# Raw residual rows transposed with their norm factor applied after the projection, and the two score maps of a head issued as one burst

**Profiler page.** The page is one execution under the profiler, slowest core; times in us unless marked ns, Lnnn a source line. Parts: engine busy times, 40 slices in busy tenths (PEclk is TensorE's granted clock), DMA queues, the critical chain, the costliest instruction groups (busy, mean ns, idle before and its releaser), DMA issues.

```text
span 1346.3 us, 18059 instructions
## 1 busy us (share of the span) xinstructions
PE 1281.0 (95%) x7793; PEld 751.6 (56%) x7793; DVE 492.5 (37%) x982; ACT 313.0 (23%) x506; POOL 74.1 (6%) x59
## 2 busy tenths in 40 slices
PE   6999999999999999999989999989999999998997
PEld 5889996444444444344368899954444444444432
DVE  6967674121112111121189676742111211111111
ACT  5556542101001100000155555321100010000001
POOL 1410003000000000000024000120000000000000
PEclk9999998999999999999989999989999999999999
DMA  8543549999999999999935335699999999999995
GB/s 247 200 175 126 188 180 402 428 427 427 428 426 427 427 427 427 428 428 425 410 129 188 125 126 188 254 416 427 427 428 427 428 427 426 427 427 427 428 423 233
DMA packets 67017, 465.67 MB, mean 346 GB/s; under 512 B 11090, under 2 KB 12148, under 8 KB 39284
## 3 DMA queue, kind: packets, MB, share of 16 engines
q1 hardware_dynamic: 66000, 464.15, 83.8%
q10 hardware_dynamic: 932, 0.28, 0.1%
HBM read 463.37 MB, written 1.05 MB: 345 GB/s over the span
## 4 chain that ended last, share of the span: by engine, by line
PE 77%; DMA 19%; DVE 2%; issue 1%; ACT 0%; DVEq 0%; POOL 0%; SPq 0%; ACTq 0%
PE ps L1578 35%; DMA ring<-in_w_exp_gate_dram 8%; PE ps L1313 8%; PE ps L1327 8%; DMA ring<-in_w_exp_up_dram 8%; PE ps L1329 8%; PE ps L1328 8%; PE ps L1675 3%; DMA vq<-in_w_exp_gate_dram 2%; PE ps L1648 2%; PE ps L1635 1%; DMA ring<-in_w_in_dram 1%; PE ps L1471 1%; PE ps L1408 1%; PE ps L1553 0%
## 5 line engine op out<-in xcount | busy, mean ns | idle before, releaser
L1578 PE MATMUL ps<-ring,qkd 128*64 128x512 f32 x1216 | 346.6, 602 | 15.3 <-DMA ring<-in_w_exp_gate_dram 7.2
L1578 PEld LDWEIGHTS ps<-ring,qkd 128*64 128x64 f32 x1216 | 110.2, 138 | 161.0 <-issue 160.7
L1327 PE MATMUL ps<-ring_split 128*128 128x256 f32 (+1 forms) x448 | 153.6, 343 | 3.1 <-DVE ring_split L843 2.7
L1578 PE MATMUL ps<-ring,qkT 128*64 128x512 f32 x512 | 155.8, 595 | 0.0
L1329 PE MATMUL ps<-ring_split 128*128 128x256 f32 (+1 forms) x448 | 148.1, 331 | 0.0
L1328 PE MATMUL ps<-ring_split 128*128 128x256 f32 (+1 forms) x448 | 148.0, 330 | 0.0
L828 DVE TENSOR_TENSOR ring_split<-ring,ring_split 128x2048 fp32r<-128x2048 f32 (+1 forms) x62 | 127.7, 2083 | 7.1 <-ACT ring_split L607 7.1
L1201 DVE SCALAR_TENSOR_TENSOR qkT_split<-ps,slot_gate,qkd_split 128x512 fp32r<-128x512 f32 x64 | 48.1, 751 | 207.9 <-ACT qkd_split L735 207.9
L1167 DVE TENSOR_TENSOR pick<-slot_no,place 128x128 bf16<-128x128 f32 x64 | 15.8, 288 | 253.1 <-PE ps L1313 253.0
L607 ACT ACTIVATE ring_split<-ring 128x2048 fp32r<-128x2048 f32 (+1 forms) x60 | 106.1, 1794 | 6.1 <-DMA ring<-in_w_in_dram 6.1
L1183 DVE SCALAR_TENSOR_TENSOR qkT<-ps,slot_rstd,qkT 128x512 f32<-128x512 f32 x32 | 36.2, 1130 | 193.5 <-PE ps L1578 193.5
(11 more groups left out here) (261 smaller groups left out, 1803.3 us busy)
## 6 DMA issues: line engine op xcount, KB each, us to landing
ring<-in_w_exp_down_dram SPq DMA_DIRECT2D x40, 2048.0 KB, 30.9
ring<-in_w_exp_gate_dram SPq DMA_DIRECT2D x38, 2048.0 KB, 25.9
ring<-in_w_exp_up_dram SPq DMA_DIRECT2D x38, 2048.0 KB, 32.7
ring<-in_w_in_dram SPq DMA_DIRECT2D x19, 2048.0 KB, 8.9
qkT<-in_w_exp_gate_dram SPq DMA_DIRECT2D x8, 2048.0 KB, 27.2
vq<-in_w_exp_up_dram SPq DMA_DIRECT2D x8, 2048.0 KB, 24.4
gT<-in_w_exp_up_dram SPq DMA_DIRECT2D x6, 2048.0 KB, 22.2
xr_hT<-in_w_exp_up_dram SPq DMA_DIRECT2D x6, 2048.0 KB, 27.3
```

What stands on the lines that cost most here:

```text
L1327: mm(out_ap, a_hi, b_hi, start=(i == 0), stop=False)
L1578: last = mm(ps[half, bank, :], a[:, half], b[e], start=(i == 0), stop=(i == len(parts) - 1))
```

**Old kernel.**

| what | value |
|---|---|
| time, median of 3 | 1347.88 us |
| profiled execution | 1348.07 us, span 1346.3 us |
| TensorE matmul busy | 1281.0 us (95%) |
| VectorE busy | 492.5 us (37%) |
| ScalarE busy | 313.0 us (23%) |
| share of the chain that ended last | PE 77%, DMA 19%, DVE 2%, issue 1% |

**Task.**

```python
for l in range(DEPTH):                                   # DEPTH 2, x (1, 256, 1024) float32
    h = rms_norm(x, ln1_g[l])
    proj = h @ w_in[l]
    qa, ka, va, qf, kf, vf, fz, gz = jnp.split(proj, split_points, axis=-1)
    qa = partial_rotary(rms_norm(split_heads(qa, 8), q_norm_diff_g[l]), cos, sin)   # 2 maps of each of 4 heads
    ka = partial_rotary(rms_norm(split_heads(ka, 8), k_norm_diff_g[l]), cos, sin)
    va = split_heads(va, 4)
    oa = causal_block_attention(qa, ka, jnp.concatenate([va, va], axis=1))
    oa = oa[:, :4] - lam * oa[:, 4:]
    oa = rms_norm(oa, subln_g[l]) * (1.0 - lambda_init)
    ya = merge_heads(oa) @ w_diff_out[l]
    qf = rms_norm(split_heads(qf, 8), q_norm_fox_g[l])
    kf = rms_norm(split_heads(kf, 8), k_norm_fox_g[l])
    log_f = jax.nn.log_sigmoid(fz + b_forget[l])
    cum = jnp.cumsum(log_f, axis=1).transpose(0, 2, 1)
    of = causal_block_attention(qf, kf, split_heads(vf, 8), cum, -cum)
    yf = merge_heads(of) @ w_fox_out[l]
    g_a, g_f = jnp.split(jax.nn.sigmoid(gz), 2, axis=-1)
    x = x + (g_a * ya + g_f * yf) @ w_o[l]
    h2 = rms_norm(x, ln2_g[l])
    # top-1 of 4 groups, top-2 of its 8 SwiGLU experts; all 32 experts' weights are read
    x = x + hierarchical_moe(h2, w_rg, b_rg, w_re, b_re, w_gate, w_up, w_down)
```

**Change tried.** The residual rows are transposed without the norm's factor. The factor goes into the copies of the token-major projections out of PSUM (ScalarE, a scale for each partition), and, for the outputs that lie transposed (forget logits and gates), into a row: VectorE makes a diagonal matrix of the factors, TensorE multiplies it by ones, VectorE copies the row out of PSUM and multiplies each gate piece by it, and ScalarE's tanh then works in place. In layer 1 VectorE does the mean squares after the splits of the first two chunks. Q and K of the differential heads are written with the two maps of a head side by side, so that one lies in rows 0 to 63 and the other in rows 64 to 127; the four score products of a head are issued together, after the gate piece of the even step (before it at step 0). The first weight chunk is split in quarters. The first product of the output branch takes all its high heads before its low heads. The code for more tokens than an expert's capacity holds, which the profile before does not show as run, is rewritten as one loop.

```diff
@@ -223,6 +223,9 @@
         gain2 = sb("gain2", [P, L, KD])
         qk_gain = sb("qk_gain", [P, 4, L, HD])
 
+        rstd_row = hT[:, 3, :]
+        rstd_diag = pT[:, :, :].rearrange("p a b -> p (a b)")[:, 4 * TT * 8 * HALF:4 * TT * 8 * HALF + TT * P].rearrange(
+            "p (t s) -> p t s", t=TT)
         lam_v = hT[:, 0:2, :].rearrange("p c t -> p (c t)").rearrange("p (i l d) -> p i l d", i=4, l=L)
         lam_p = hT[:, 2, :].rearrange("p (i l d) -> p i l d", i=2, l=L)
         lam_s = sb("lam_s", [P, 2, L])
...
@@ -618,8 +624,8 @@
                         last = act.activation(h_hi[:, c, :], ps[:, b, (c % 2) * T:(c % 2 + 1) * T], ACT.Copy,
                                               scale=gains[:, bass.ds(l * KD + c, 1)])
                     last.then_inc(h_hi_ready, 1)
-                if l == 0:
-                    split_hi(0, 2, 2)
+                for q in range(2 if l else 0, QUARTERS):
+                    split_hi(0, q, 1)
                 split_hi(1, 0, 2)
                 split_hi(1, 2, 2)
                 act.wait_ge(params_in, 16 * PARAMS)
@@ -640,12 +646,15 @@
                         act.wait_ge(tok_psum, l * 12 + 2 * j + t + 1)
                         src = ps[:, token_bank(j, t), :]
                         if j < 2:
-                            dst = qk_diff[:, j, t, :]
+                            dst = qk_diff[:, j, t, :].rearrange("p (b a d) -> p a b d", a=2, b=DIFF)
+                            src = src.rearrange("p (a b d) -> p a b d", a=2, b=DIFF)
                         elif j < 4:
                             dst, src = qk_fox[:, j - 2, t, :, 0:HD], src.rearrange("p (m d) -> p m d", m=8)
                         else:
                             dst = val[:, t, 512 * (j - 4):512 * (j - 3)]
-                        act.activation(dst, src, ACT.Copy).then_inc(tok_sb, 1)
+                        if j == 0:
+                            act.wait_ge(rstd_ready, l * len(STATS) + NORM1 + t + 1)
+                        act.activation(dst, src, ACT.Copy, scale=rstd[:, NORM1 + t, 0:1]).then_inc(tok_sb, 1)
                     if j < 5:
                         split_hi(j + 2, 0, 2)
                         split_hi(j + 2, 2, 2)
@@ -669,8 +678,8 @@
                                        accum_out=row_sum[:, s, 0:1])
                         act.activation(buf[:, P:3 * P], buf[:, P:3 * P], ACT.Exp, bias=neg_max[:, s, 1:2],
                                        accum_out=row_sum[:, s, 1:2]).then_inc(exp_done, 1)
-                        act.wait_ge(gz_psum, l * 16 + s + 1)
-                        act.activation(gT[:, s, :], ps[:, s % 2, 0:T], ACT.Tanh, scale=0.5).then_inc(gz_sb, 1)
+                        act.wait_ge(gz_scaled, l * 16 + s + 1)
+                        act.activation(gT[:, s, :], gT[:, s, :], ACT.Tanh, scale=0.5).then_inc(gz_sb, 1)
                     if s == MAPS:
 
                         for b in range(2):
                                              op0=ALU.mult, op1=ALU.add,
                                              accum_out=meansq[:, k + t, 0:1]).then_inc(meansq_ready, 1)
 
-                def normed(k, t):
-
-                    dve.wait_ge(rstd_ready, l * len(STATS) + (k + t + 1))
-                    dve.tensor_scalar(hn[:, t, :], xr[:, t, :], rstd[:, k + t, 0:1], None, ALU.mult).then_inc(hn_ready, 1)
-
                 def split_lo(n, q, quarters):
 
-                    dve.wait_ge(w_hi, l * SPLITS + (QUARTERS * n + (4 if (n, q) == (0, 2) else q + quarters)))
+                    dve.wait_ge(w_hi, l * SPLITS + (QUARTERS * n + q + quarters))
                     dve.tensor_tensor(part_of(ring_split, SLOT_OF[n], q, quarters), part_of(ring, SLOT_OF[n], q, quarters),
                                       part_of(ring_split, HI_SLOT[n], q, quarters).bitcast(F32),
                                       ALU.subtract).then_inc(w_lo, quarters)
 
-                for t in range(TT):
-                    if l == 0:
+                if l == 0:
+                    dve.sem_inc(ov_added, 4)
+                    for t in range(TT):
                         dve.wait_ge(x_loaded[t], 16)
-                    square_mean(NORM1, t)
-                for t in range(TT):
-                    normed(NORM1, t)
-                split_lo(0, 0, 2)
+                        square_mean(NORM1, t)
 
                 for b in range(4):
+                    if l:
+                        split_lo(0, b, 1)
                     dve.wait_ge(h_hi_ready, l * 4 + b + 1)
                     for c in (2 * b, 2 * b + 1):
                         last = dve.scalar_tensor_tensor(out=h_lo[:, c, :], in0=ps[:, b, (c % 2) * T:(c % 2 + 1) * T],
                                                         scalar=gains[:, bass.ds(l * KD + c, 1)],
                                                         in1=h_hi[:, c, :].bitcast(F32), op0=ALU.mult, op1=ALU.subtract)
                     last.then_inc(h_lo_ready, 1)
-                split_lo(0, 2, 1)
-                split_lo(0, 3, 1)
+                if l == 0:
+                    for q in range(QUARTERS):
+                        split_lo(0, q, 1)
                 split_lo(1, 0, 2)
                 split_lo(1, 2, 2)
+                if l:
+                    for t in range(TT):
+                        square_mean(NORM1, t)
                 dve.wait_ge(fz_w_hi, l + 1)
                 dve.tensor_tensor(w_fz_lo[:, :, :], w_fz[:, bass.ds(l, 1), :, :].rearrange("p a c n -> p (a c) n"),
                                   w_fz_hi[:, :, :].bitcast(F32), ALU.subtract).then_inc(fz_w_lo, 1)
                 if l == 0:
                     constants()
                     constants_of_exp()
+                for t in range(TT):
+                    dve.wait_ge(rstd_ready, l * len(STATS) + NORM1 + t + 1)
+                    last = dve.tensor_scalar(rstd_diag[:, t, :], ident[:, :], rstd[:, NORM1 + t, 0:1], None, ALU.mult)
+                last.then_inc(diag_ready, 1)
                 dve.tensor_copy(sub_gain_now[:, :], sub_gain[:, bass.ds(l, 1)])
 
 
                 def forget_bent():
+                    dve.wait_ge(rb_psum, l + 1)
+                    dve.tensor_copy(rstd_row, ps[:, 6, 0:T])
+                    done()
                     dve.wait_ge(fz_psum, l + 1)
-                    dve.tensor_scalar(fz_z[:, :], ps[0:FOX, 7, 0:T], bf[:, bass.ds(l, 1)], None, ALU.add)
+                    dve.tensor_tensor(fz_z[:, :], ps[0:FOX, 7, 0:T], rstd_row[0:FOX, :], ALU.mult)
+                    done()
+                    dve.tensor_scalar(fz_z[:, :], fz_z[:, :], bf[:, bass.ds(l, 1)], None, ALU.add)
                     done()
                     dve.tensor_scalar(fz_n[:, :], fz_z[:, :], -1.0, None, ALU.mult)
                     done()
@@ -984,6 +1001,9 @@
                             last.then_inc(p_ready, 1)
                         else:
                             dve.reciprocal(row_inv[:, s - 1, :], row_sum[:, s - 1, :])
+                    if s < MAPS:
+                        dve.wait_ge(gz_psum, l * 16 + s + 1)
+                        dve.tensor_tensor(gT[:, s, :], ps[:, s % 2, 0:T], rstd_row, ALU.mult).then_inc(gz_scaled, 1)
                     u = last_unit(s - 3)
                     if u is not None:
                         done()
@@ -1299,7 +1319,7 @@
                             dve.scalar_tensor_tensor(out=xh, in0=ps[:, 4 + g, :],
                                                      scalar=gate_over[:, t, bass.ds(e, 1)], in1=xh, op0=ALU.mult,
                                                      op1=ALU.add).then_inc(ov_added, 1)
-                done()
+                dve.drain().then_inc(x_whole, 1)
             dve.drain().then_inc(x_final, 1)
 
 
@@ -1331,11 +1350,15 @@
 
             for l in range(L):
                 def transposes():
-                    pe.wait_ge(hn_ready, l * 2 + 2)
+                    if l:
+                        pe.wait_ge(x_whole, l)
+                    else:
+                        for t in range(TT):
+                            pe.wait_ge(x_loaded[t], 16)
                     for c in range(KD):
                         for t in range(TT):
                             last = nc.tensor.transpose(ps[:, c // 2, (c % 2) * T + t * P:(c % 2) * T + (t + 1) * P],
-                                                       hn[:, t, P * c:P * (c + 1)], ident[:, :])
+                                                       xr[:, t, P * c:P * (c + 1)], ident[:, :])
                         if c % 2:
                             last.then_inc(hT_psum, 1)
 
@@ -1373,6 +1396,11 @@
                 project(0)
 
                 project(1)
+                pe.wait_ge(diag_ready, l + 1)
+                for t in range(TT):
+                    last = group(ps[:, 6, P * t:P * (t + 1)], [(ones_r[:, :].bitcast(F32), rstd_diag[:, t, :])])
+                last.then_inc(rb_psum, 1)
+                pe.wait_ge(gains_sb, 1)
                 pe.wait_ge(fz_w_lo, l + 1)
```

(85 more changed lines are left out.)

**Predicted.** The matrix engine bounds the two fronts, and time saved there moves the expert stages too. Terms: 3.2 + 1.8 + 4 + 2.4 - 0.8 = 10.6 us, so 1337.3 us, 8 times in 10 between 1331.5 and 1343.5.

**Effect.** The edit saved 0.8% of the run time.

The changed kernel takes 1338.51 us (median of 4, 1335.3 to 1340.21) against 1348.82 us for the kernel before: ratio 0.992, 95% interval 0.9899 to 0.9941. Run once more beside the kernel before it took 1338.8 us against 1347.97, ratio 0.9934 (0.9918 to 0.9951). So it is 9 to 10 us faster, and the interval of the second comparison is 6.6 to 11.1 us.

The account below looks back on a forecast made before the run.

Parts of the forecast that it names:

- Layer 1 start: First projections of layer 1: x transposed raw, first matmul near 678.2 us instead of 683.05; first token tile ends 3.2 us earlier.
- the matmuls that spread the factor: New matmuls spreading the norm's factor over the columns, a cost of about 0.4 us per layer, 0.8 us in all.
- Layer 0 start: First projections of layer 0: a weight quarter replaces half a chunk plus h; 15.19 becomes about 13.4, 1.8 us off.
- Branch: First output matmul of each layer: starting with the high heads hides about 1.2 us per layer, 2.4 us in all.
- Scores: Differential heads' scores in attention: two maps per burst save 0.75 us at each of eight bursts, 6 us; 4 us net.
- I subtract 1 us of new waits per layer: Attention steps: VectorE's 16 more products per layer, shorter period and the later burst cost 1 us of waits per layer.
- The strongest way to slower: Attention: in-order VectorE becomes the limit, 2 us of waiting at each of eight bursts, about 1351 us; slower 0.04.

**Why the forecast of the time held, and where its terms did not.**

**Main cause.** The kernel is faster because TensorE stands still for less time at four places of the fronts, the start of each layer and the first output product of each layer. The expert stages behind them move forward with it: they are bound by transfers, with the DMA engines busy all the time at 427 GB/s before and after, and their first output products start 3.4 us sooner in layer 0 (258.55 against 261.96 us) and 10.9 us sooner in layer 1 (919.05 against 929.98 us), the clock's part (below) included. The raw transposes with the late factor alone took 1342.96 us against 1347.15 (ratio 0.9965, 0.9955 to 0.9975), about half of the whole; nearly all of it is the start of layer 1, where x goes to the transposes without waiting for mean squares, power and scaling (3.0 us), and that of layer 0 (0.9 us in the profile of the whole change). The order of the branch's first product alone, put into the kernel before, gave 1345.05 us against 1347.97 (ratio 0.9976, 0.9963 to 0.999), 2.5 us in the trace. The bursts give the least, 1.0 us by the traces. With 0.3 us that the late factor takes off the attention steps the sum by the stages is 7.7 us. The whole change measured 9.2 us when it was timed beside the kernel before a second time (1338.8 against 1347.97, interval 6.6 to 11.1), so the stages alone are within the interval.

**Layer 1 start, forecast 3.2 us less 0.4 for the matmuls that spread the factor, measured 3.0 in all.** The four spreading matmuls take 0.36 us (697.32 to 697.68). The forecast said that the first matmul would come 4.9 us sooner but that VectorE, which interleaves weight quarters and low parts of h, would set the pace of the first tile. The trace shows just that: the time from the copy of the last rows of x out of PSUM to the first projection matmul fell from 9.5 to 4.7 us, and TensorE then waits 0.25 to 0.7 us ahead of each of the next pieces.

**Layer 0 start, forecast 1.8 us less 0.4, measured 0.9.** The first matmul came at 13.61 us instead of 15.19, 1.6 us sooner where 1.8 was forecast. In the changed kernel the chain then runs through the transfer of the second weight chunk (until 19.65 us), its splits and VectorE's work on Q and K; the transposes of Q and K start 0.9 us sooner (75.41 against 76.31). In another execution of the same kernel that transfer ended 0.9 us later (20.45 against 19.57 us), and the transposes of Q and K started at 76.31, no sooner at all. In five more executions with raw transposes they started at 75.20 to 75.46 us. The forecast reckoned with the first weight chunk alone; once that one is faster, the arrival of the second sets the pace.

**Branch, forecast 1.2 us per layer, measured 1.25.** The wait for the low heads fell from 1.79 to 0.15 us; with this part alone in the kernel before, attention fell from 99.35 to 98.11 us per layer.

**Scores, forecast 4 us net, measured 1.0: the term that missed most.** Its gross part was right and even low. It put 0.75 us on each of eight bursts; a burst of both maps takes 0.86 to 0.91 us where two maps took 0.85 each, 0.8 us less, and with both maps read from one half of the rows the burst takes 1.50 us, so the halves overlap. The Trainium skill states this in "TensorEngine Tiling (Array Packing)", section "Key Properties": different tiles can load weights and multiply in parallel; the 0.86 against 1.50 us agree. Against the kernel with all else changed but one map at a time, TensorE's busy time in the attention of a layer (from the transposes of Q and K to the last head transposes) fell by 3.3 us (97.74 to 94.46). The step that failed is "I subtract 1 us of new waits per layer": the waits were 2.75 us per layer (1.98 us at attention step 4 and 0.77 at step 8, both for VectorE's low split of gate weights), so of the saving 0.48 us per layer was left (97.94 to 97.46 us). The forecast had the right engine and a wait of the wrong size.

Where the waits come from is in the two traces. VectorE works in order, and it ends the low split that TensorE needs at step 4 at 32.2 us behind the transposes of Q and K, against 32.1 with one map at a time. TensorE comes to that split at 30.3 us instead of 33.1, since two bursts have saved it 1.6 us and the third now stands behind the gate piece instead of ahead of it. VectorE could not follow: at step 2 it stands idle 1.10 us for the burst behind the gate piece, and then the burst's maxima, the products of the two maps and the gate's factor take 3.2 us before it comes to the split. Two more runs change one of these each. With the bursts moved ahead of the gate piece attention took 96.00 us in layer 1, 1.45 less; 0.65 us of that are shorter waits (2.10 us, now for the maxima) and the rest is TensorE's busy time. In layer 0 the clock fell behind that wait and attention took 97.49 us, no less than before the move. With the factor left out of the gates, which takes VectorE's 16 products away, attention took 96.28 to 96.63 us, 0.8 to 1.2 less, nearly all of it waiting. So both the late place of the burst and the new products carry part of the waits, the place of the burst costs more in time at full clock, and neither alone takes the wait away; whether both together would was not tried.

**The rest is mostly the clock, and that the total fitted is partly luck.** The sum of the forecast, 10.6 us, met 10.3 us in the first comparison, though the stages give only 7.7. Its scores were 3 us too large and its start of layer 0 by 0.5 us, and what fills the gap was no term of the forecast. The profiled execution of the kernel before has TensorE at half clock in places where it ends the chain, as in the last pair of experts of layer 0 (start:end in us, length, busy time and count of matmul, weight load, VectorE, ScalarE and GpSimd, granted clock, DMA share, GB/s):

```profile
662.00:664.00 2.00, 1.47 (x4) 0.53 (x6) 0.00 (x0) 0.48 (x1) 0.00 (x0) 0.61 1.01 394
664.00:668.00 4.00, 4.00 (x16) 1.18 (x14) 0.00 (x0) 0.00 (x0) 0.00 (x0) 0.77 1.04 386
```

and the changed kernel does not:

```profile
658.00:660.00 2.00, 1.31 (x8) 0.65 (x10) 0.00 (x0) 0.60 (x1) 0.00 (x0) 1.00 1.00 395
660.00:664.00 4.00, 4.00 (x20) 1.24 (x18) 0.00 (x0) 0.00 (x0) 0.00 (x0) 1.00 1.04 389
```

The 32 matmuls of that piece took 8.75 us against 7.11. But this is no fixed gain: a second profile of the changed kernel has 8.81 us for the same piece and a span of 1341.2 us against 1333.6. The mean granted clock was 0.980 to 0.987 in 26 executions of the kernel before and 0.985 to 0.990 in eight of the changed one. That fewer standstills keep the clock up on average is plausible by these numbers, and it isn't shown.

**The strongest way to slower** was that VectorE becomes the limit and costs 2 us at each burst. VectorE did become the limit, at two steps of each layer, four waits where the forecast priced eight: 5.5 us in all, which took back most of what the bursts saved and nothing else.

**What to carry to other kernels.**

When work is taken from the engine that ends the chain, sum up what the next engine must finish between two of its waits, in its own order, and look for the piece with the latest deadline: here a weight split that stands behind a chain that has nothing to do with it turned 3.3 us of saved matmul time per layer into 0.5. Issue what starts such a chain ahead of independent work: moving the burst before the gate piece was worth 1.45 us in the layer that stayed at full clock. A factor that commutes with a projection can be applied behind it, so that the transposes start as soon as the rows are there (3.0 us at the start of layer 1), if the engine that applies it has room.

**What the runs showed of the hardware.**

- A standstill of TensorE of 2 us can cost 3.5 us. Behind the same wait (1.98 and 1.99 us) the granted clock stayed at 1.00 in one execution and fell to 0.50 in another, that is from 2.4 to 1.2 GHz, and the next step took 1.5 us longer. Both layers of the second execution show the fall and neither layer of the first. The Trainium skill, "TensorE: Matmul & The Clock Gate", section "What's actually happening", gives 1.2 GHz for the throttled state and 2.4 GHz for the released one; the matmuls of 256 columns, 0.12 us apart at one and 0.21 us apart at the other, agree.
- Score products over 64 rows that lie in different halves of the 128 rows overlap almost fully: 0.86 us for both maps of a head, 1.50 us with both in one half, 0.85 us for one map alone.
- A map over 64 rows takes 0.85 us of the chain and one over 66 rows, with the same columns, 0.66 us; part of this is idle time: behind six of the eight maps over 64 rows in layer 0 of the kernel before, and behind none over 66 rows, the next weight load starts after 0.33 us with nothing that it waits for in the trace. That the change of the row form is the reason is likely and not shown.
